# Hybrid decoder layer on eight cores: the split parts' memory as weight slots, queries of all heads in one run, scores left in PSUM, nine gather slots a table

## The chip, the cores and the metric

The kernel runs on the eight cores of one Trainium2 chip. Every core gets the same weights and computes the output of its own 64 of the 512 tokens; nothing passes between the cores. The metric is the device time of the slowest core in microseconds (us). Three runs of the kernel before gave 1229.41, 1229.94 and 1231.37 us, median 1229.94. The profile shows one further execution, of 1218.98 us, whose slowest core (core 0) has a span of 1217.3 us from its first to its last instruction.

## What is computed

One decoder layer: a layer norm of the embedding, a mixer of sixteen heads (eight gated DeltaNet heads, four stick-breaking attention heads, four heads that read 256 memory tokens), a projection by `w_out`, a residual layer norm, and a mixer over 16384 single-neuron experts (PEER). The last part is the one in which most of the change lies:

```python
def peer_ffn(h, wq, keys1, keys2, u, v):
    q = (xt @ wq).reshape(B * T, PEER_HEADS, 2, PEER_D_HALF)             # 8 heads, two halves of 128
    s1 = einsum('thd,kd->thk', q[:, :, 0], keys1)                        # 128 keys a half
    s2 = einsum('thd,kd->thk', q[:, :, 1], keys2)
    v1, i1 = top_k(s1, 16); v2, i2 = top_k(s2, 16)
    cand_s = v1[..., :, None] + v2[..., None, :]                         # 256 candidates
    top_s, pos = top_k(cand_s, 16)
    idx = take_along_axis(i1[..., :, None] * 128 + i2[..., None, :], pos)
    gate = softmax(top_s)
    act = gelu(einsum('td,thkd->thk', x, u[idx]))
    out = einsum('thk,thkd->td', gate * act, v[idx])
h = layer_norm(DEEPNORM_ALPHA * h + out, ln2_w, ln2_b)
```

Each token reads 8 x 16 rows of `u` and as many of `v`, 2048 floats each.

## The kernel before, in words

The program of a core is a row of phases, each ended by a barrier of all engines: constants, `embed`, `attention`, `delta_net`, `mix_out`, `experts`. SP issues the loads of weights, in one order written out by hand; GpSimd (POOL) issues the gathers.

**Weights come in units** of 128 x 2048 floats (1024 KB), numbered in the order in which they are used: memory, attention, DeltaNet (up to `OUT0`), 16 of `w_out` (`OUT0` to `Q0`), 16 of `peer_wq` (`Q0` to `UNITS`). A unit lies in a slot (`SLOT`); before a load, SP waits until the slot's earlier unit has been read (`wait_slot`). There are six slots in `w_raw`, and five more (`late_raw`) that exist from `mix_out` on.

**Most units of `w_out` are split** in a rounded part `hi` (ScalarE, `split_hi`, L274) and the rest `lo` (VectorE in four pieces, `split_piece`, L289), and TensorE multiplies both (`mix`, L1138). Before, the parts of `w_out` units lie in the memory of the activations' own parts `act_hi` and `act_lo`, which are done with by then, and a slot is free as soon as its unit is split.

**`delta_net`** runs the eight DeltaNet heads one after the other; TensorE fills its waits with projections for the next head and, in the last head, with `mix`. **`mix_out`** adds the last head's share, does the first layer norm on VectorE, transposes `h1`, and projects the queries of expert head 0.

**`experts`.** For each of the eight heads TensorE projects the queries (`project_queries`, L1706: 16 matmuls, `h1` as the stationary operand, 256 columns of weights moving), ScalarE copies them (L1882), TensorE transposes them (L1863), ScalarE copies again (L1884), TensorE makes the scores (L1871), ScalarE copies these to SBUF (L1890), and VectorE chooses the experts (`route`, L1924 to L1968). The 128 partitions hold the 64 tokens twice, each half doing eight of a head's sixteen experts: so a head has eight steps, the phase 64. In a step POOL gathers 128 rows of `u` and, four steps later, of `v` (L2030); VectorE takes the dot product of a `u` row with `h1` (`dot`, L1974), ScalarE the gelu of four at a time, and VectorE adds the weighted `v` row five steps later (`accumulate`, L1990). There are five slots for gathered rows of each table; a gather waits until the row five earlier has been used. At the end TensorE folds the two halves (L1876), and VectorE does the second layer norm.

## Time and profile before

| | us |
|---|---|
| median of three runs | 1229.94 |
| the profiled execution | 1218.98 |
| its span on core 0 (others 1199.0 to 1216.3) | 1217.3 |
| VectorE busy, share of the span | 796.6 (65%) |
| TensorE matmuls busy | 778.5 (64%) |
| GpSimd busy | 363.6 (30%) |
| ScalarE busy | 215.3 (18%) |
| moved by the DMAs | 243.87 MB, mean 200 GB/s |

Busy shares are means over phases with different limits, so the rows below go by stretches. The last third of the span is the expert phase, in which TensorE has little to do. A wait is put down to what ended last.

### The profile page before, as it was taken

Reading aid. Unit: us, or ns where it says so; the run is one execution under the profiler, and the core shown is the slowest. Engines: PE = TensorE matmul, PEld = TensorE weight load, DVE = VectorE, ACT = ScalarE, POOL = GpSimd, SP = SyncE. Lnnn points to the kernel's source line nnn. Section 1 sums busy time; section 2 is a strip of 40 time slices with the busy share of each in tenths; the row PEclk is TensorE's granted clock in tenths of the full one; section 3 lists DMA queues with packets and bytes.
Section 4 is the critical chain, followed back from the end, with each engine's and each line's share of the span. In section 5 each row is a group of like instructions: output and inputs, shape, how many; then the busy total and the mean of one; then the engine's idle time right before and its main releaser. Section 6 shows DMA issues by size and latency. Waiting matters only on the chain. (4 is left out here: it accounts for less than half of the span.)

```text
span 1217.3 us, 11803 instructions; the slowest of 8 cores (1199.0 to 1217.3 us)
## 1 busy us (share of the span) xinstructions
PE 778.5 (64%) x4534; PEld 645.9 (53%) x4534; DVE 796.6 (65%) x1392; ACT 215.3 (18%) x385; POOL 363.6 (30%) x238
## 2 busy tenths in 40 slices
PE   4669999999799999999999897643032030000001
PEld 2669888877688888888888574532021020000000
DVE  5891010114467676676766796288898987989778
ACT  1544121222102212022120340101011010100000
POOL 3673313331101011010100100143745635466511
PEclk9879899999799999999999999886565665555555
DMA  7638344212531231213313296999999999999994
GB/s 237 208 108 267 136 139 138 86 53 26 151 114 62 111 113 44 104 50 133 113 42 106 104 318 215 330 333 344 322 339 341 327 327 321 342 341 330 338 339 161
DMA packets 38811, 243.87 MB, mean 200 GB/s; under 512 B 4801, under 2 KB 9185, under 8 KB 9441
## 3 DMA queue, kind: packets, MB, share of 16 engines
q0 software_dynamic: 18432, 134.23, 32.6%
q1 hardware_dynamic: 16626, 107.05, 26.9%
q10 hardware_dynamic: 3696, 1.84, 0.9%
q8 instruction: 36, 0.59, 0.2%
q14 instruction: 21, 0.17, 0.1%
HBM read 242.03 MB, written 1.06 MB: 200 GB/s over the span
## 5 line engine op out<-in xcount | busy, mean ns | idle before, releaser
L1974 DVE SCALAR_TENSOR_TENSOR u_rows<-u_rows,h 128x2048 f32<-128x2048 f32 x64 | 146.4, 2290 | 49.5 <-DMA u_rows<-in_peer_u,expert 49.2
L312 PE MATMUL bank<-act_hi,w_hi 128*128 128x512 f32 x384 | 167.5, 436 | 2.1 <-PEq L165 2.1
L312 PE MATMUL bank<-act_lo,w_hi 128*128 128x512 f32 x384 | 161.7, 421 | 0.0
L312 PE MATMUL bank<-act_hi,w_lo 128*128 128x512 f32 x384 | 161.5, 421 | 0.0
L1990 DVE SCALAR_TENSOR_TENSOR acc<-v_rows,weights,acc 128x2048 f32<-128x2048 f32 (+1 forms) x67 | 150.7, 2254 | 2.2
L2030 POOL DMA_INDIRECT v_rows<-in_peer_v,expert x64 | 98.2, 1535 | 164.1 <-DVE acc L1990 151.2
L321 PEld LDWEIGHTS bank<-act_own,w_raw 128*128 128x128 f32 x768 | 122.4, 199 | 15.4 <-issue 1.7
L2030 POOL DMA_INDIRECT u_rows<-in_peer_u,expert x64 | 115.7, 1807 | 46.6 <-issue 18.9
L1863 PE MATMUL bank<-ident,q 128*128 128x128 f32 x16 | 4.8, 392 | 193.6 <-ACT q L1882 193.6
L321 PE MATMUL bank<-act_own,w_raw 128*128 128x64 f32 (+1 forms) x768 | 116.4, 268 | 1.3 <-PEq L165 1.3
L1650 POOL TENSOR_TENSOR inv_norm<-sq_sum,half_neg 128x5 f32<-128x5 f32 x8 | 9.6, 1202 | 345.6 <-DVE sq_sum L1418 345.6
L1876 PE MATMUL bank<-acc,both 128*64 128x512 f32 x8 | 5.9, 903 | 158.2 <-DVE acc L1990 158.2
L1863 PEld LDWEIGHTS bank<-ident,q 128*128 128x128 f32 x16 | 2.1, 181 | 196.8 <-ACT q L1882 196.8
L281 POOL TENSOR_TENSOR w_lo<-w_raw,w_hi 128x2048 fp32r<-128x2048 f32 (+1 forms) x18 | 77.9, 4330 | 64.1 <-ACT w_hi L274 63.9
L1876 PEld LDWEIGHTS bank<-acc,both 128*64 128x64 f32 x8 | 1.6, 211 | 161.9 <-DVE acc L1990 159.8
L312 PEld LDWEIGHTS bank<-act_hi,w_hi 128*128 128x128 f32 x384 | 74.0, 193 | 15.6 <-issue 6.1
L312 PEld LDWEIGHTS bank<-act_lo,w_hi 128*128 128x128 f32 x384 | 74.1, 193 | 10.7 <-issue 1.9
L312 PEld LDWEIGHTS bank<-act_hi,w_lo 128*128 128x128 f32 x384 | 74.0, 193 | 10.7 <-issue 1.0
L274 ACT ACTIVATE w_hi<-w_raw 128x2048 fp32r<-128x2048 f32 x33 | 62.7, 1904 | 25.9 <-DMA w_raw<-in_w_mem_kv 22.9
L1900 ACT ACTIVATE dots<-dots 128x4 f32<-128x4 f32 x16 | 3.3, 205 | 326.6 <-DVE u_rows L1974 326.6
L1706 PE MATMUL bank<-w_raw,h_t 128*128 128x256 f32 x176 | 46.3, 426 | 6.6 <-DMA w_raw<-in_peer_wq 6.6
L869 DVE COPY att_o<-bank 64x256 f32<-64x256 f32 x4 | 1.7, 417 | 72.3 <-PE bank L746 72.3
(330 smaller groups left out, 1653.0 us busy)
## 6 DMA issues: line engine op xcount, KB each, us to landing
w_raw<-in_w_gdn SPq DMA_DIRECT2D x32, 1024.0 KB, 8.8
w_raw<-in_w_att SPq DMA_DIRECT2D x16, 1024.0 KB, 10.9
w_raw<-in_w_out SPq DMA_DIRECT2D x16, 1024.0 KB, 8.8
w_raw<-in_peer_wq SPq DMA_DIRECT2D x11, 1024.0 KB, 15.5
w_raw<-in_w_mem_kv SPq DMA_DIRECT2D x8, 1024.0 KB, 9.5
late_raw<-in_peer_wq SPq DMA_DIRECT2D x5, 1024.0 KB, 13.2
w_raw<-in_mem SPq DMA_DIRECT2D x2, 1024.0 KB, 9.9
h<-in_x SPq DMA_DIRECT2D x2, 1024.0 KB
```

The lines of the kernel that those rows point to most:

```text
L274: act.activation(self.parts(c)[0], self.slot(c), ACT.Copy).then_inc(self.s_hi, 1)
L281: eng.tensor_tensor(lo[:, cols], self.slot(c)[:, cols], hi[:, cols].bitcast(F32), ALU.subtract).then_inc(self.s_lo, PIECES)
L312: mm = pe.matmul(out, w, x, start=(m == 0), stop=(m == SPLIT_MM - 1))
L321: mm = pe.matmul(out, self.slot(c)[:, k * P:(k + 1) * P], x[:, k, :], start=(k == 0), stop=(k == PLAIN_MM - 1))
L1650: pool.tensor_tensor(inv_norm[:, :], sq_sum[:, :], core.half_neg[:, :], ALU.pow).then_inc(s_inv_norm, 1)
L1706: mm = pe.matmul(core.bank[:, QUERY_BANK, 0:2 * P], h1_t[:, k, :], core.slot(c)[:, j * 2 * P:(j + 1) * 2 * P], start=(k == 0), stop=(k == ...
L1863: mm = pe.transpose(bank[:, 1, u * P:(u + 1) * P], q[:, u, :], core.ident[:, :])
L1876: pe.matmul(bank[0:OWN, 4 + d, :], core.both[:, 0:OWN], cols(acc, d), start=True, stop=True).then_inc(s_folded, 1)
L1900: act.activation(dots[:, here], dots[:, here], ACT.Gelu).then_inc(s_gelu, 1)
L1974: dve.scalar_tensor_tensor(out=x, in0=x, scalar=1.0, in1=h1[:, :], op0=ALU.mult, op1=ALU.mult, accum_out=dots[:, e:e + 1]).then_inc(s_dot, 1)
L1990: dve.scalar_tensor_tensor(out=acc[:, some], in0=v_rows[:, e % V_SLOTS, some], scalar=weights[:, e:e + 1], in1=acc[:, some], op0=ALU.mult, ...
L2030: pool.indirect_dma_start(rows[:, e % slots, :], None, dram[table], bass.IndirectOffsetOnAxis(ap=expert[:, e:e + 1], axis=0)).then_inc(lan ...
```

## The change

**Slots.** The memory of `act_hi`, `act_lo`, `w_hi` and `w_lo` gets a second name as float32 slots: four slots each in the first two, two each in the others, 18 with the six of `w_raw`. `late_raw` goes. The `lo` part of a `w_out` unit is now made in place, in the unit's own slot; the `hi` parts go round four places in `act_hi` as before. A slot with a split unit is therefore free when TensorE has used the unit, no longer when it is split. Units `OUT0+6` to `OUT0+9` go to the memory of `act_lo` once the last DeltaNet projection has read it.

**Queries.** `project_queries` now has the weights as the stationary operand and 64 columns of `h1` moving: 32 matmuls of 128x64 a head. The queries come out transposed, so one copy by ScalarE (two instructions, each writing the 64 tokens twice) stands for copy, transpose and copy. Each head's scores have a place of their own in PSUM, and VectorE reads them there.

**Gathers.** Nine slots for each table, in the slots of `peer_wq` units that have been used (and two in a new tile); the first gather into a slot waits for that unit's use.

```diff
+HI_SLOT, LO_SLOT, PART_SLOT = RAW, RAW + 4, RAW + 8
+SLOTS = RAW + 12
-QUERY_BANK, SCORE_BANK = OUT_BANK[0], (0, 3)
+QUERY_BANK = OUT_BANK[:2]
+SCORES = [(4, 0, 1), (5, 0, 2), (1, 0, 3), (6, 0, 5), (6, 1, 5), (7, 0, 7), (7, 1, 7), (0, 0, 8)]
-SLOT = [c % (EARLY if c < UNITS_MEM else RAW) for c in range(Q0 + RAW)]
-SLOT += [RAW + n for n in range(LATE_RAW)]
...
+SLOT = [c % (EARLY if c < UNITS_MEM else RAW) for c in range(OUT0 + RAW)]
+SLOT += [LO_SLOT + i for i in range(4)]
+SLOT += [SLOT[OUT0 + i] for i in range(UNITS_OUT - RAW - 4)]
...
     def wait_slot(self, sp, c):
-        before = EARLIER[c][-1:]
-        if before and IS_SPLIT[before[0]]:
+        before, n = EARLIER[c][-1:], SLOT[c]
+        if before and IS_SPLIT[before[0]] and before[0] <= OUT0:
             self.wait_split(sp, before[0])
         elif before:
-            sp.wait_ge(self.s_plain_used, ORDER[before[0]] + 1)
+            self.wait_used(sp, before[0])
+        elif n >= PART_SLOT:
+            self.wait_used(sp, OUT0)
+        elif n >= LO_SLOT:
+            sp.wait_ge(self.s_split_used, ORDER[OUT0])
+        elif n >= HI_SLOT:
+            self.wait_used(sp, MIX_SPLIT[len(MIX_SPLIT) - HI_RING + n - HI_SLOT])
...
-        mm = pe.matmul(core.bank[:, QUERY_BANK, 0:2 * P], h1_t[:, k, :], core.slot(c)[:, j * 2 * P:(j + 1) * 2 * P],
-                       start=(k == 0), stop=(k == KD - 1))
+        for u in range(2):
+            mm = pe.matmul(core.bank[:, QUERY_BANK[u], 0:OWN], core.slot(c)[:, (2 * j + u) * P:(2 * j + u + 1) * P], h1_t[:, k, 0:OWN],
+                           start=(k == 0), stop=(k == KD - 1))
...
-    U_SLOTS, V_SLOTS, V_LATE, LAG, GROUP = 5, 5, 4, 5, 4
+    U_SLOTS, V_SLOTS, V_LATE, LAG, GROUP = 9, 9, 4, 5, 4
...
+        U_PLACES = [(core.slots[LN1_SLOT + i], Q0) for i in range(2)] + [(core.slot(Q0 + i), Q0 + i) for i in range(2)]
+        U_PLACES += [(rows[:, i, :], None) for i in range(2)] + [(core.slot(Q0 + i), Q0 + i) for i in range(2, 5)]
+        V_PLACES = [(core.slot(Q0 + i), Q0 + i) for i in range(5, 14)]
...
             queries(0)
-            scores(0)
             act.preload_act_table_set("exp_and_others")
-            for h in range(PH):
-                if h + 1 < PH:
-                    queries(h + 1)
-                    scores(h + 1)
...
+            queries(1)
+            exps(0)
+            queries(2)
+            exps(1)
+            act.preload_act_table_set("gelu_and_others")
+            queries(3)
+            gelu(0)
+            queries(4)
+            queries(5)
+            gelu(1)
+            queries(6)
+            queries(7)
...
-                dve.wait_ge(s_score, h + 1)
-                top16(score, left, best, best_i, 2)
+                dve.wait_ge(s_score_mm, SCORES[h][2])
+                top16(scores(h), left, best, best_i, 2)
...
+                tile, c = places[e % len(places)]
+                if e < len(places) and c is not None:
+                    core.wait_used(pool, c)
```

SP's queue of loads, from the last units of `w_out` to the last of `peer_wq`, before (the name in brackets is the semaphore waited for: `w_lo_done` is a finished split, `w_plain_used` and `w_split_used` a unit that TensorE has used; other names there are older uses of a number):

```order
L251 DMA w_raw<-in_w_out 128x2048 [waits w_lo_done] x7
L251 DMA w_raw<-in_peer_wq 128x2048 [waits w_lo_done] x2
L1069 DMA w_raw<-in_ln_w 128x2048 [waits w_lo_done]
L1069 DMA w_raw<-in_ln_b 128x2048 [waits w_lo_done]
L251 DMA w_raw<-in_peer_wq 128x2048 [waits w_lo_done]
...
L1737 DMA keys<-in_peer_keys 128x256
L251 DMA late_raw<-in_peer_wq 128x2048 x5
L251 DMA w_raw<-in_peer_wq 128x2048 [waits w_plain_used]
L251 DMA w_raw<-in_peer_wq 128x2048 [waits w_lo_done,ln_emb_rows_scaled]
L251 DMA w_raw<-in_peer_wq 128x2048 [waits w_lo_done]
...
L251 DMA w_raw<-in_peer_wq 128x2048 [waits w_plain_used] x5
```

and now:

```order
L274 DMA act_lo_raw<-in_w_out 128x2048 [waits w_split_used] x4
L274 DMA w_raw<-in_w_out 128x2048 [waits w_lo_done]
L274 DMA w_raw<-in_w_out 128x2048 [waits w_plain_used] x2
L1092 DMA w_hi_raw<-in_ln_w 128x2048 [waits w_split_used]
L1092 DMA w_hi_raw<-in_ln_b 128x2048
L274 DMA w_lo_raw<-in_peer_wq 128x2048 [waits w_split_used] x2
L274 DMA w_raw<-in_w_out 128x2048 [waits w_split_used] x3
L274 DMA act_lo_raw<-in_peer_wq 128x2048 [waits w_split_used] x4
L274 DMA w_raw<-in_peer_wq 128x2048 [waits w_split_used] x2
L274 DMA act_hi_raw<-in_peer_wq 128x2048 [waits w_split_used]
...
L1761 DMA keys<-in_peer_keys 128x256
L274 DMA w_raw<-in_peer_wq 128x2048 [waits w_plain_used]
```

Before, five `peer_wq` units stood in the expert phase, each behind the use of an earlier one (the last row); now all but one stand in `delta_net`, ahead of the keys, and two of them ahead of the last three units of `w_out`.

POOL's queue at the first gathers of the expert phase, before (`attention_prob_t_copied` is the count of dot products here):

```order
L2030 DMA u_rows<-in_peer_u,expert 128x2048 [waits embed_rows_loaded0]
L2030 DMA u_rows<-in_peer_u,expert 128x2048 x4
L2030 DMA v_rows<-in_peer_v,expert 128x2048
L2030 DMA u_rows<-in_peer_u,expert 128x2048 [waits attention_prob_t_copied]
L2030 DMA v_rows<-in_peer_v,expert 128x2048
```

and now (`embed_weight_loaded` is the count of chosen experts, `attention_o_rstd` that of dot products):

```order
L2056 DMA w_hi_raw<-in_peer_u,expert 128x2048 [waits w_plain_used,embed_weight_loaded]
L2056 DMA w_hi_raw<-in_peer_u,expert 128x2048 [waits w_plain_used]
L2056 DMA w_lo_raw<-in_peer_u,expert 128x2048 [waits w_plain_used] x2
L2056 DMA rows<-in_peer_u,expert 128x2048
L2056 DMA act_lo_raw<-in_peer_v,expert 128x2048 [waits w_plain_used]
L2056 DMA rows<-in_peer_u,expert 128x2048
L2056 DMA w_raw<-in_peer_v,expert 128x2048 [waits w_plain_used]
...
L2056 DMA w_hi_raw<-in_peer_u,expert 128x2048 [waits attention_o_rstd]
```

The sixth `u` gather no longer waits for the first dot product, the tenth does; in its place the first gathers wait for TensorE's use of `peer_wq` units.

TensorE's queue for one head after another in the expert phase (heads 0 and 1), before:

```order
L1863 MATMUL bank<-ident,q 128x128 [waits ln_emb_rows_weighed]
L1863 MATMUL bank<-ident,q 128x128
L1871 MATMUL bank<-keys,q_t 128x128 [waits const_filled,embed_mem_weight_spread]
L1871 MATMUL bank<-keys,q_t 128x128
L1706 MATMUL bank<-w_raw,h_t 128x256 [waits w_loaded2,ln_emb_rows_weighed]
L1706 MATMUL bank<-w_raw,h_t 128x256 x7
```

and now:

```order
L1890 MATMUL bank<-keys,q_t 128x128 [waits const_filled,ln_emb_rows_weighed]
L1890 MATMUL bank<-keys,q_t 128x128
L1730 MATMUL bank<-h_t,act_lo_raw 128x64 [waits w_loaded10,ln_emb_rows_weighed]
L1730 MATMUL bank<-h_t,act_lo_raw 128x64 x15
L1730 MATMUL bank<-h_t,act_lo_raw 128x64 [waits w_loaded11]
```

The transposes are gone, and a head's unit takes sixteen narrow matmuls for eight wide ones. VectorE's queue has the same instructions in the same order as before; only what the first of them read in a head is PSUM now.

## Rows read from the trace of the kernel before

**Rows 1.** The page: DMA share in 40 slices, the gathers' queue, one issue group.

```profile
DMA  7638344212531231213313296999999999999994
...
q0 software_dynamic: 18432, 134.23, 32.6%
...
w_raw<-in_w_out SPq DMA_DIRECT2D x16, 1024.0 KB, 8.8
```

**Rows 2.** Stretches of core 0: length, each engine's busy us, PEclk, DMA share, GB/s.

```profile
660.00:700.00 40.00, 35.85 (x202) 25.57 (x201) 29.35 (x68) 11.76 (x21) 4.44 (x4) 1.00 0.23 81
700.00:781.00 81.00, 64.47 (x314) 46.54 (x313) 57.98 (x127) 20.74 (x17) 1.27 (x4) 0.91 0.87 284
740.00:760.00 20.00, 15.57 (x54) 8.79 (x53) 11.59 (x25) 1.20 (x2) 1.10 (x2) 0.89 0.56 189
781.00:1200.00 419.00, 66.17 (x260) 53.30 (x258) 353.91 (x479) 30.28 (x66) 213.90 (x128) 0.58 0.99 334
800.00:820.00 20.00, 5.60 (x26) 4.58 (x25) 15.03 (x18) 0.82 (x2) 13.31 (x8) 0.75 1.00 343
1200.00:1217.00 17.00, 5.86 (x8) 1.57 (x8) 11.90 (x19) 0.00 (x0) 0.57 (x1) 0.60 0.14 31
```

**Rows 3.** The same view, core 2, one stretch.

```profile
900.00:1000.00 100.00, 21.32 (x76) 17.09 (x76) 89.90 (x128) 8.87 (x18) 52.89 (x33) 0.59 0.99 327
```

**Rows 4.** SP in order of time: start, length, instruction, count.

```profile
692.80 27.68 SPq L251 DMA_DIRECT2D w_raw<-in_w_out  x9
723.99 4.67 SPq L251 DMA_DIRECT2D w_raw<-in_peer_wq  x2
...
769.23 0.99 SPq L251 DMA_DIRECT2D w_raw<-in_peer_wq  x2
784.10 9.34 SPq L251 DMA_DIRECT2D w_raw<-in_peer_wq  x3
```

**Rows 5.** POOL in order of time; in brackets the idle time ahead and its cause.

```profile
780.98 1.21 POOL L2030 DMA_INDIRECT u_rows<-in_peer_u,expert  x1 [11.56 <-DVE expert L1962]
...
787.47 0.94 POOL L2030 DMA_INDIRECT v_rows<-in_peer_v,expert  x1 [0.30 <-issue]
804.56 2.75 POOL L2030 DMA_INDIRECT u_rows<-in_peer_u,expert  x1 [16.14 <-DVE u_rows L1974]
```

**Rows 6.** The page's costliest groups: busy us, mean ns, idle time before, releaser.

```profile
L1974 DVE SCALAR_TENSOR_TENSOR u_rows<-u_rows,h 128x2048 f32<-128x2048 f32 x64 | 146.4, 2290 | 49.5 <-DMA u_rows<-in_peer_u,expert 49.2
L2030 POOL DMA_INDIRECT v_rows<-in_peer_v,expert x64 | 98.2, 1535 | 164.1 <-DVE acc L1990 151.2
```

**Rows 7.** The chain that ended last, in order of time: its last accumulate.

```profile
1200.85 0.76 DVE acc L1990
```

**Rows 8.** ScalarE in order of time: head 0's queries and scores.

```profile
769.26 0.38 ACT L1882 ACTIVATE q<-bank 128x256 f32<-128x256 f32 x1 [3.58 <-PEq L165]
770.17 0.38 ACT L1884 ACTIVATE q_t<-bank 128x256 f32<-128x256 f32 x1 [0.53 <-PE bank L1863]
771.36 0.39 ACT L1890 ACTIVATE score<-bank 128x256 f32<-128x256 f32 x1 [0.80 <-PE bank L1871]
```

**Rows 9.** VectorE in order of time: a copy from SBUF and from PSUM, head 0's gates.

```profile
728.94 0.29 DVE L1511 COPY inv<-inv_t 64x256 f32<-64x256 f32 x1
729.15 0.41 DVE L1513 COPY inv<-bank 64x256 f32<-64x256 f32 x1
...
790.27 0.16 DVE L1965 RECIPROCAL gate_inv<-gate_total 128x1 f32<-128x1 f32 x1 [9.61 <-ACT gate L1894]
```

**Rows 10.** TensorE in order of time: 128x64 matmuls in a run, queries, scores.

```profile
154.93 3.68 PE L321 MATMUL bank<-act_own,w_raw 128*128 128x64 f32 x32
...
770.61 0.71 PE L1871 MATMUL bank<-keys,q_t 128*128 128x128 f32 x4 [0.47 <-ACT q_t L1884]
777.93 9.59 PE L1706 MATMUL bank<-w_raw,h_t 128*128 128x256 f32 x32 [6.61 <-DMA w_raw<-in_peer_wq]
...
789.46 7.07 PE L1706 MATMUL bank<-w_raw,h_t 128*128 128x256 f32 x32
```

More of the change, by code:

```diff
@@ L183, in sem, with over @@
             return ctx.enter_context(nc.semaphore(name))
+        def over(name, other, shape, dt=F32, other_shape=None, other_dt=F32R):
+            place = -(-nc.sbuf_base // 32) * 32
+            return sb(name, shape, dt), nc.alloc_sbuf_tensor_at(other, other_shape or shape, other_dt, offset=place)
         self.ident = sb("ident", [P, P])
@@ L1017, in later @@
             return unit(h + 2, u) if h + 2 < GH else MIX_SPLIT[(K, V).index(u)]
-        MIX_SPLIT = [c for c in range(OUT0, Q0 - 1) if IS_SPLIT[c]]
         EARLY_HI = 4
@@ L1737, in _ @@
             sp.dma_start(keys[:, :, :], dram["peer_keys"].rearrange("p (s k) -> p s k", s=2)).then_inc(s_keys, 16)
-            for c in range(Q0 + RAW, Q0 + RAW + LATE_RAW):
-                core.load_unit(sp, c)
-            core.load_unit(sp, Q0 + RAW - 1)
-            sp.wait_ge(s_normed, DB)
-            for c in range(Q0 + 2, Q0 + 4):
-                core.load_unit(sp, c)
+            core.load_unit(sp, UNITS - 1)
         @block.tensor
@@ L1839, in cols, with scores @@
             return tile[:, d * COLS:(d + 1) * COLS]
-        out_rows = v_rows[0:OWN, 0, :]
+        def scores(h):
+            place, half, _ = SCORES[h]
+            return bank[:, place, half * 2 * KEYS:(half + 1) * 2 * KEYS].rearrange("p (u k) -> p u k", u=2)
+        out_rows = V_PLACES[0][0][0:OWN, :]
         @block.sync
         def _(sp):
-            for c in range(Q0 + RAW + LATE_RAW, UNITS):
-                core.load_unit(sp, c)
-            sp.wait_ge(core.s_plain_used, ORDER[UNITS - 1] + 1)
+            core.wait_used(sp, UNITS - 1)
             for tile, name in ((ln_w, "ln2_w"), (ln_b, "ln2_b")):
@@ L1858, in _ @@
                 if h:
[L1859 removed]
+                    pe.wait_ge(s_q_t, h)
                     project_queries(core, pe, h1_t, h, range(KD))
[L1861 to L1866 removed]
                 pe.wait_ge(s_q_t, h + 1)
@@ L1870, in _ @@
                 for u in range(2):
-                    mm = pe.matmul(bank[:, SCORE_BANK[h % 2], u * KEYS:(u + 1) * KEYS], q_t[:, u, :], keys[:, u, :], start=True, stop=True)
+                    mm = pe.matmul(scores(h)[:, u, :], q_t[:, u, :, :].rearrange("p a n -> p (a n)"), keys[:, u, :], start=True, stop=True)
                 mm.then_inc(s_score_mm, 1)
+            pe.wait_ge(s_read, PH)
             for d in range(DB):
@@ L1880, in queries @@
             def queries(h):
[L1881 to L1890 removed]
+                core.wait_used(act, Q0 + 2 * h + 1)
+                for u in range(2):
+                    q = bank[:, QUERY_BANK[u], 0:OWN].unsqueeze(1).to_broadcast([P, HALVES, OWN])
+                    ins = act.activation(q_t[:, u, :, :], q, ACT.Copy)
+                ins.then_inc(s_q_t, 1)
             def exps(h):
@@ L2028, in _, with gather @@
         def _(pool):
-            def gather(table, e, rows, slots, landed):
-                pool.indirect_dma_start(rows[:, e % slots, :], None, dram[table],
-                                        bass.IndirectOffsetOnAxis(ap=expert[:, e:e + 1], axis=0)).then_inc(landed[e % slots], 16)
+            def gather(table, e, places, landed):
+                tile, c = places[e % len(places)]
+                if e < len(places) and c is not None:
+                    core.wait_used(pool, c)
+                pool.indirect_dma_start(tile, None, dram[table],
+                                        bass.IndirectOffsetOnAxis(ap=expert[:, e:e + 1], axis=0)).then_inc(landed[e % len(places)], 16)
             pool.iota(iota[:, :], pattern=[[1, TOPK]], base=0, channel_multiplier=0,
@@ L2040, in _ @@
                         pool.wait_ge(s_dot, i - U_SLOTS + 1)
[L2041 removed]
+                    gather("peer_u", i, U_PLACES, s_u)
                 if i >= V_LATE:
```

105 lines of the change are left out of this document (48 added, 57 removed).

## The prediction

> **What bounds the kernel now.** I read the page's slices first: the DMA engines are nine tenths busy or more in the last sixteen of forty [rows 1]. The stretch view puts a size on it: from 781 us, when the first gather is issued [rows 5], to 1200 us the DMAs are busy 99% of the time at 334 GB/s, VectorE 353.9 of 419 us, TensorE 66 [rows 2]. Each `dot` group waits for gathered rows, 49.2 us in all [rows 6], while POOL waits 151.2 us for a free slot; so neither VectorE nor POOL sets the pace. The expert phase is a transfer of a fixed number of bytes, and it ends when the last `v` row has landed. After 1200 us the DMAs move 31 GB/s for 17 us, 0.53 MB, which is the output alone [rows 2]: the last gather landed at 1200.0, and its accumulate followed at 1200.85 [rows 7].
>
> So the questions are how many bytes are left at the first gather, when that comes, and whether the DMAs stay busy. 419.0 us at 334 GB/s are 139.9 MB. The gathers are 134.23 MB [rows 1] and the second norm's parameters 1.05 MB (2 x 512 KB), so 4.6 MB were something else: SP issues the last five `peer_wq` units at 769.23 (two) and from 784.10 to 793 (three) [rows 4], 1024 KB each [rows 1], 5.2 MB, part of it landed by 781. Meanwhile POOL, with five slots, issues six gathers by 788 and then stands 16.14 us [rows 5]; the DMAs are full all the same, since they are moving weights.
>
> Ahead of this lies room. Between 660 and 700 us the DMAs are busy 23% (81 GB/s), and from 740 to 760 56% [rows 2]: SP waits there for slots.
>
> **The change part by part.**
>
> *Slots.* The eighteen slots let SP run ahead. By the new order five units of `w_out` can go out when the last DeltaNet projection ends, inside the idle stretch of [rows 2]; before, nine were issued from 692.80 on [rows 4]. What is left from about 698 on is four units of `w_out`, the two norm vectors spread over 128 partitions and sixteen of `peer_wq`: 22 x 1.05 = 23.1 MB. From 700 to 781 the DMAs moved 284 GB/s x 81 us = 23.0 MB at a share of 0.87 [rows 2]; at a full share (327 GB/s) 23.1 MB take 71 us. Supply allows it: `w_out` units are used up at the old pace, each use frees one or two slots, and only the very last `peer_wq` unit waits for `mix_out`. All of `peer_wq` has thus landed near 770, some ten us ahead of the first gather, and no weights compete with the gathers.
>
> Bytes after the first gather: 134.23 + 1.05 = 135.28 MB, at 334 GB/s 405.0 us.
>
> *Does the mix wait for its weights?* A slot now comes free after TensorE's use, later than after the split, and two `peer_wq` units and the norm vectors go ahead of the last three `w_out` units. Ten units are in flight, one is used up every four us or so, so a load has tens of us; the five transfers ahead cost 16 us at 327 GB/s. I take 0, with 0 and 5 us as bounds (two transfers late by one slot's time).
>
> *Start of the gathers.* Head 0's path loses a copy, the transposes and the copy of the scores. From 769.26 to the score copy's start 771.36 and through it are 2.5 us [rows 8]; in their place stand two copies of half the size (at most 0.38 each), and the score matmuls of 0.71 [rows 10], together 1.4 with hand-overs: 1.1 us gained. VectorE reads the scores from PSUM in six instructions a head. Rows of before bound the price: the copy from PSUM took 0.41 us against 0.29 from SBUF [rows 9], so 0 to 0.12 each, 0.7 a head; I take 0.3. First gather at 781.0 - 0.8 = 780.2. The eight heads' 2 to 6 us fall on VectorE, whose 49.2 us of waits [rows 6] cover them.
>
> The Trainium skill speaks against this part ("VectorE: DVE Perf Modes", Rules for kernel authors): for many operations on a matmul's output it says to copy PSUM to SBUF first. By it the sum would be the same, since the 49.2 us hide the price either way; no run here shows these operations on PSUM yet.
>
> Head 0's gates waited 9.61 us for ScalarE [rows 9], which was held by head 1's queries, and those by weights that had not landed (TensorE's 6.61 us) [rows 10]. This goes, and the first dot product comes some 10 us sooner; it is worth nothing by itself, because the rows land at the DMAs' pace.
>
> *Will the DMAs start dry?* They are idle at 780 now. No row shows the time from issue to flow by itself: it is not below 0, and at most the 8.8 us in which a unit of `w_out` landed [rows 1] less the 3.14 us of its own bytes (below), 5.7, which still holds queueing behind other units; I take 2, and keep both ends. And `v` gathers wait for the use of units 5 to 13, so for heads 2 to 6 on TensorE. A head is 64 records of 128x64 (a matmul of this type shows as two); 32 took 3.68 us at the upper clock level [rows 10], so 7.4 us a head, against 7.07 before [rows 10], and about 1.5 for copies and scores: 8.9. Head 1 starts near 771, so unit 13 (head 6) is used by 771 + 6 x 8.9 = 824. The gathers ahead of the one that waits for it are 13 of `u` and 8 of `v`; at 1.05 MB / 334 GB/s = 3.14 us each they keep the DMAs busy until 782.2 + 21 x 3.14 = 848. The margin is 24 us.
>
> *End.* Flow from 782.2 for 405.0 us: the last row lands at 1187.2 instead of 1200.0, -12.8. Before, it waited 0.85 us for VectorE, which was still on earlier rows; with nine slots these are done, -0.8. What follows is unchanged.
>
> **Sum:** -12.8 - 0.8 = -13.6 us, against a profiled span of 1217.3 (its execution took 1218.98). The median shown is 1229.94, 11 us above that execution; the saved bytes are the same, so 1229.94 - 13.6 = **1216**.
>
> **The rivals.**
>
> *The queries become the bound (slower).* The narrow matmuls leave TensorE's gaps between heads, and it may fall to its lower level: the granted clock of the whole expert phase was 0.58 [rows 2], and head 1's queries, begun after 6.61 us of idling, took 9.59 us against 7.07 [rows 10]. At 1.2 GHz a head is 14.7 us plus 1.9, unit 13 comes at 771 + 6 x 14.7 + 5 x 1.9 = 869, and the DMAs have run dry since 848 less 2: 23 us lost, -13.6 + 23 = +9, 1239. It costs from a head of 12.4 us on and eats the whole gain at about 14.7. Against it: head 2, begun a few us after head 1, ran its whole 7.07 us at the upper level [rows 10].
>
> The Trainium skill has this rule ("TensorE: Matmul & The Clock Gate", A second HAM failure mode: psum-queue depth-cycling): short idling between groups of matmuls can make the clock swing between its levels. The row of head 2 does not bear it out for gaps of about two us.
>
> *The weights are not earlier after all (no change).* If SP, whose queue is in order, stands behind some slot as long as before, up to five units still fall behind 781, 3.14 us each; with all five, 1230. For it speaks that slots are freed later now; against it the count of 18 for 11.
>
> *More in flight, more bytes a second (faster still).* With nine slots a table up to eighteen gathers are queued. The best 20 us stretch had 343 GB/s [rows 2]; 135.28 MB at that rate take 394.4 us, -10.6 more: 1206. Against it: the DMAs were 99% busy with ten slots, so a deeper queue finds no idle time. The Trainium skill's "HBM Reference" (Specifications) gives some 358 GB/s for each of two cores that stream at once; by that the time would be 1189, and no stretch of these rows reaches it.
>
> *The mix waits for weights.* 5 us by the bound above: 1221, still faster.
>
> **How the numbers follow.** Chances: the forecast 0.74, the faster rate 0.08, the mix that waits 0.06, weights not earlier 0.06, queries as the bound 0.06. About 0.2% (2.5 us) can be told from no change: faster 0.88, same 0.06, slower 0.06. The forecast's own range comes from the start-up (0 to 5.7 us, so 1214 to 1220) and the rate: core 2 had 327 GB/s in one stretch of 100 us [rows 3], by which 135.28 MB take 413.7 us and the time is 1225; with a rate half-way to either end 1211 to 1221, which I take as its own range. The range reaches from 1206 (343 GB/s) to 1226; outside it lie the two rivals without gain and a rest on the fast side.
>
> **What the profile after would show.** SP's last `peer_wq` unit issued by about 755 and a dip of the DMA share just before 780; POOL's first thirteen gathers or so without the 16 us stand; a DMA share of 0.99 from 783 on with 135.3 MB until the last row lands near 1187; VectorE's waits for gathered rows still there (some 40 us or more), since it has less than 350 us of work in 405. TensorE's queries in runs of 7 to 8 us a head, done by about 835. Head 0's gates without ScalarE's wait. The forecast is wrong if the DMA share falls below 0.95 between 790 and 860, if loads of `peer_wq` stand behind 781, if `delta_net` ends later than before, or if the rate in the expert phase leaves 327 to 343 GB/s.

## The result, and the profile after

The changed kernel is slower. It took 1240.84 us against 1231.64 for the kernel before: a ratio of 1.0066, interval 1.005 to 1.0083. In a later group of runs the ratio was 1.0099 (1.0061 to 1.0137). The forecast was 1216.

In some executions cores run the phases ahead of `mix_out` at a lower clock (in the profile of the changed kernel 0.94 granted on core 4 and 0.98 on core 7 from 100 to 700 us) and start `mix_out` some 20 us late, and the ratios leave out the longest of these executions, so 1.0066 is not the quotient of the two medians. Two lengths are therefore read below from each core's trace that do not hold those phases: from the start of `mix_out`'s first matmul to the first gather, and from there to the core's last instruction.

The lines of the page that answer to [rows 1], on core 4, the slowest of the profiled execution (1241.05 us):

```profile
PEclk9877788899899999999999999555555555555555
DMA  7628341230631422314313799478999999999994
...
q0 software_dynamic: 18432, 134.23, 32.1%
```

The bytes of the gathers are the same. The DMA row has a dip (4, 7, 8) where it was full before, and the clock granted to TensorE (PEclk, in tenths of 2.4 GHz) is at half from the same slice to the end. Stretches of core 4, columns as in [rows 2]:

```profile
780.00:800.00 20.00, 18.74 (x89) 18.55 (x88) 8.36 (x35) 2.33 (x4) 0.70 (x2) 0.50 0.19 70
799.45:805.00 5.55, 5.02 (x24) 4.83 (x24) 0.49 (x3) 0.64 (x4) 4.33 (x5) 0.50 0.44 156
810.00:820.00 10.00, 9.47 (x45) 9.28 (x45) 5.34 (x20) 0.92 (x5) 0.70 (x1) 0.50 0.87 294
820.00:830.00 10.00, 10.00 (x49) 10.00 (x49) 9.94 (x11) 1.01 (x1) 3.39 (x3) 0.50 0.65 210
830.00:880.50 50.50, 48.63 (x225) 47.88 (x224) 23.85 (x47) 1.76 (x10) 18.38 (x14) 0.50 0.84 275
880.50:900.00 19.50, 15.98 (x72) 15.50 (x72) 2.23 (x4) 3.53 (x8) 7.49 (x8) 0.50 0.95 310
900.00:1222.00 322.00, 0.00 (x0) 0.00 (x0) 306.31 (x377) 17.25 (x34) 185.01 (x99) 0.50 0.99 336
```

From 900 us on the DMAs are full at 336 GB/s, as before. Between the first gather (799.45) and 900 they lose, length by idle share, 3.1 + 1.3 + 3.5 + 8.1 + 1.0 = 17.0 us (from 805 to 810 they lose nothing). TensorE is busy nearly all that time, at 1.2 GHz. Its rows, which answer to [rows 10]:

```profile
763.97 3.67 PE L1768 MATMUL bank<-w_raw,o_last 128*128 128x512 f32 x8 [1.18 <-PEq L175]
770.89 1.78 PE L1775 MATMUL bank<-ident,h 128*128 128x128 f32 x8 [3.25 <-DVE h L426]
772.46 3.51 PE L1730 MATMUL bank<-h_t,w_lo_raw 128*128 128x64 f32 x16
...
780.78 6.93 PE L1730 MATMUL bank<-h_t,w_lo_raw 128*128 128x64 f32 x32
788.96 1.22 PE L1890 MATMUL bank<-keys,q_t 128*128 128x128 f32 x4 [1.26 <-ACT q_t L1904]
789.98 13.75 PE L1730 MATMUL bank<-h_t,act_lo_raw 128*128 128x64 f32 x64
```

A head is 13.75 us of matmuls, and 15.3 from one head's first to the next head's; the forecast had 7.4 and 8.9. Head 0, inside `mix_out`, takes 19.3 us from the first transposes (770.89) to the end of its scores (790.18). Who waits for TensorE stands in POOL's rows (compare [rows 5]):

```profile
799.45 1.21 POOL L2056 DMA_INDIRECT w_hi_raw<-in_peer_u,expert  x1 [10.83 <-DVE expert L1985]
...
804.69 0.94 POOL L2056 DMA_INDIRECT rows<-in_peer_u,expert  x1 [0.30 <-issue]
819.30 0.93 POOL L2056 DMA_INDIRECT act_lo_raw<-in_peer_v,expert  x1 [13.68 <-PE bank L1730]
...
827.78 2.53 POOL L2056 DMA_INDIRECT w_raw<-in_peer_v,expert  x1 [6.30 <-PE bank L1730]
...
880.50 0.94 POOL L2056 DMA_INDIRECT w_raw<-in_peer_v,expert  x1 [4.65 <-PE bank L1730]
```

The first gather comes 35.5 us after `mix_out`'s first matmul (763.97). The first `v` gather then stands 13.68 us for a `peer_wq` unit of head 2, and so on up to unit 13 at 880.50. VectorE's waits for the gates of heads 0 to 2 (compare [rows 9]):

```profile
804.44 0.16 DVE L1988 RECIPROCAL gate_inv<-gate_total 128x1 f32<-128x1 f32 x1 [5.30 <-ACT gate L1909]
819.74 0.16 DVE L1988 RECIPROCAL gate_inv<-gate_total 128x1 f32<-128x1 f32 x1 [4.29 <-ACT gate L1909]
897.67 0.16 DVE L1988 RECIPROCAL gate_inv<-gate_total 128x1 f32<-128x1 f32 x1 [37.32 <-ACT gate L1909]
```

And what ScalarE did during the last of them:

```profile
880.27 0.45 ACT L1904 ACTIVATE q_t<-bank 128x128 f32<-128x128 f32 x2 [14.76 <-PE bank L1730]
895.57 0.45 ACT L1904 ACTIVATE q_t<-bank 128x128 f32<-128x128 f32 x2 [14.86 <-PE bank L1730]
897.32 0.22 ACT L1909 ACTIVATE gate<-gate 128x16 f32<-128x16 f32 x1
```

ScalarE takes head 2's exponential only after the copies for heads 6 and 7, each of which waits for a slow head: VectorE stands 37 us. The loads did what was forecast. SP's rows (compare [rows 4]):

```profile
758.79 0.65 SPq L274 DMA_DIRECT2D act_hi_raw<-in_peer_wq  x1
...
767.67 0.33 SPq L274 DMA_DIRECT2D w_raw<-in_peer_wq  x1
```

All but the last unit of `peer_wq` are issued by 760 us, the last at 767.67, and the DMA share of 0.19 between 780 and 800 shows that little is left when the gathers begin. The chain's end, to [rows 7], 21 us later than there, of which 14 were lost before `mix_out` (its first matmul came at 763.97, in the profile before at 749.84):

```profile
1222.22 0.76 DVE acc L2013
```

### The profile page after: what moved, and what is told of

It is laid out like the page before. It is cut to its first block and busy times, and to the rows that moved or that the text cites. A ratio compares the mean times of both kernels' runs of the same rounds, so it can differ in the third digit from the quotient of the medians.

```text
span 1239.3 us, 12263 instructions; the slowest of 8 cores (1212.4 to 1239.3 us)
## 1 busy us (share of the span) xinstructions
PE 834.6 (67%) x4774; PEld 715.3 (58%) x4774; DVE 801.0 (65%) x1392; ACT 209.8 (17%) x377; POOL 367.2 (30%) x238
## 5 line engine op out<-in xcount | busy, mean ns | idle before, releaser
L336 PE MATMUL bank<-act_hi,w_hi 128*128 128x512 f32 x384 | 170.5, 444 | 2.1 <-PEq L175 2.1
L345 PEld LDWEIGHTS bank<-act_own,w_raw 128*128 128x128 f32 x768 | 126.1, 206 | 15.4 <-issue 1.7
L345 PE MATMUL bank<-act_own,w_raw 128*128 128x64 f32 (+1 forms) x768 | 120.4, 275 | 1.3 <-PEq L175 1.3
L336 PEld LDWEIGHTS bank<-act_hi,w_hi 128*128 128x128 f32 x384 | 76.2, 199 | 15.6 <-issue 6.3
L2013 DVE SCALAR_TENSOR_TENSOR acc<-w_raw,weights,acc 128x2048 f32<-128x2048 f32 x35 | 82.2, 2349 | 1.0
L2056 POOL DMA_INDIRECT w_raw<-in_peer_v,expert x35 | 60.6, 1730 | 48.1 <-PE bank L1730 20.5
L1997 DVE SCALAR_TENSOR_TENSOR act_lo_raw<-act_lo_raw,h 128x2048 f32<-128x2048 f32 x21 | 48.0, 2287 | 10.3 <-DMA act_lo_raw<-in_peer_u,expert 10.2
L2056 POOL DMA_INDIRECT act_hi_raw<-in_peer_v,expert x21 | 38.5, 1834 | 42.7 <-DVE acc L2013 22.4
L2013 DVE SCALAR_TENSOR_TENSOR acc<-act_hi_raw,weights,acc 128x2048 f32<-128x2048 f32 x21 | 49.3, 2348 | 0.8
L336 PE MATMUL bank<-mem_hi,w_hi 128*128 128x256 f32 x128 | 40.0, 312 | 10.7 <-DVE mem_lo L628 6.9
L1524 DVE TENSOR_TENSOR inv_t<-inv_t,bank 128x512 f32<-128x512 f32 x40 | 27.5, 688 | 30.3 <-PE bank L1221 30.1
## 6 DMA issues: line engine op xcount, KB each, us to landing
w_raw<-in_w_gdn SPq DMA_DIRECT2D x32, 1024.0 KB, 10.1
w_raw<-in_peer_wq SPq DMA_DIRECT2D x6, 1024.0 KB, 15.6
act_lo_raw<-in_w_out SPq DMA_DIRECT2D x4, 1024.0 KB, 11.6
```

The costliest lines, as they stand in the source:

```text
L336: mm = pe.matmul(out, w, x, start=(m == 0), stop=(m == SPLIT_MM - 1))
L345: mm = pe.matmul(out, self.slot(c)[:, k * P:(k + 1) * P], x[:, k, :], start=(k == 0), stop=(k == PLAIN_MM - 1))
L1524: dve.tensor_tensor(inv_t[:, :], inv_t[:, :], bank[:, 5, :], ALU.add).then_inc(s_xt, 1)
L1997: dve.scalar_tensor_tensor(out=x, in0=x, scalar=1.0, in1=h1[:, :], op0=ALU.mult, op1=ALU.mult, accum_out=dots[:, e:e + 1]).then_inc(s_dot, 1)
L2013: dve.scalar_tensor_tensor(out=acc[:, some], in0=V_PLACES[e % V_SLOTS][0][:, some], scalar=weights[:, e:e + 1], in1=acc[:, some], op0=ALU. ...
L2056: pool.indirect_dma_start(tile, None, dram[table], bass.IndirectOffsetOnAxis(ap=expert[:, e:e + 1], axis=0)).then_inc(landed[e % len(place ...
```

## Experiments

Each group of runs shares a chip and that chip's runs of the kernel before. The lengths are medians of the eight cores, in us: A from `mix_out`'s first matmul to the first gather, B from there to the core's last instruction. B differs by some 8 us between chips, so it is compared within a group.

| group | kernel | ratio to before (interval) | A | B |
|---|---|---|---|---|
| first | before | | 30.5 | 434.3 |
| first | changed | 1.0066 (1.005 to 1.0083) | 35.4 | 439.5 |
| 2 | 128 columns | 0.9872 (0.9822 to 0.9923) | 29.5 | 429.7 |
| 2 | old queries | 0.9878 (0.9808 to 0.9948) | 30.2 | 429.3 |
| 2 | before, narrow queries | 1.0045 (1.0006 to 1.0083) | 35.9 | 436.0 |
| 2 | exponential early | 1.0072 (1.0028 to 1.0116) | 35.4 | 445.4 |
| 3 | 128 columns in head 0 alone | 0.9992 (0.9962 to 1.0021) | 29.7 | 427 or 441 |
| 3 | five slots, narrow | 1.0107 (1.0058 to 1.0155) | 35.5 | 438.1 |
| 3 | five slots, 128 columns | 0.9936 (0.9902 to 0.997) | 29.6 | 429.1 |
| 3 | half the products | 0.9898 (0.9859 to 0.9937) | 29.6 | 428.6 |
| 4 | 128 columns, second norm early | 0.9841 (0.9795 to 0.9887) | 29.5 | 417.2 |
| 4 | 128 columns | 0.9878 (0.9837 to 0.9919) | 29.3 | 421.7 |
| 4 | five slots, narrow, exponentials first | 1.0009 (0.9974 to 1.0044) | 35.5 | 431.3 |
| 5 | five slots, narrow, queries spread | 0.9973 (0.9955 to 0.999) | 35.4 | 425.0 |
| 5 | 128 columns | 0.9918 (0.9887 to 0.9949) | 29.2 | 423.1 |
| 5 | changed | 1.0099 (1.0061 to 1.0137) | 35.5 | 438.5 |

**128 columns moving.**

```diff
-            mm = pe.matmul(core.bank[:, QUERY_BANK[u], 0:OWN], core.slot(c)[:, (2 * j + u) * P:(2 * j + u + 1) * P], h1_t[:, k, 0:OWN],
+            mm = pe.matmul(core.bank[:, QUERY_BANK[u], 0:P], core.slot(c)[:, (2 * j + u) * P:(2 * j + u + 1) * P], h1_t[:, k, :],
```

> The changed kernel, but each query matmul moves all 128 columns of h1 (both copies of the 64 tokens) where it moved 64; the copies behind it read the same 64 columns as before, so the output is the same. Theory (the narrow matmuls hold TensorE at its lower level, a head then takes 15.3 us, and the first gathers wait for units that are used late): if twice the columns bring the granted clock back to 1.0, a head takes 8 to 9 us, the first gather comes some 5 us earlier, the DMA share between 800 and 900 us rises from 0.72-0.87 to 0.98, and the time is 1240.8 - 5 - 17 = about 1218 (1214 to 1222). If the clock stays at 1.2 GHz, twice the columns make a head longer, not shorter: a 128x128 product took 0.61 us there (two in 1.22), 32 of them up to 19.5 us, and the time goes to about 1240.8 + 7 x 4 x 0.7 = 1250 to 1260. Rival A (ScalarE's order, which puts head 2's exponential behind the queries of heads 6 and 7 and stops VectorE for 37 us, is the cost): it follows the head's length too, so it does not part from the theory here. Rival B (gathers into used weight slots, nine a table, are dear by themselves, whatever the queries take): no change, 1236 to 1242.

Measured 0.9872. TensorE in order of time on its slowest core, core 7:

```profile
755.64 1.32 PE L1775 MATMUL bank<-ident,h 128*128 128x128 f32 x8 [3.25 <-DVE h L426]
756.98 3.59 PE L1730 MATMUL bank<-h_t,w_lo_raw 128*128 128x128 f32 x16
...
760.84 1.95 PE L1730 MATMUL bank<-h_t,w_lo_raw 128*128 128x128 f32 x16
...
768.61 7.31 PE L1730 MATMUL bank<-h_t,act_lo_raw 128*128 128x128 f32 x64
```

Two stretches of the same core:

```profile
780.00:800.00 20.00, 18.93 (x167) 18.55 (x166) 18.20 (x47) 2.69 (x8) 14.96 (x11) 1.00 0.90 271
...
803.00:1186.00 383.00, 25.75 (x199) 24.99 (x197) 327.64 (x425) 21.55 (x45) 192.75 (x115) 0.54 0.99 332
```

Here too the engine comes out of the same wait (3.25 us) and does its first sixteen records in 3.59 us, at a granted clock of 0.55. The next sixteen take 1.95, at 1.00: the clock has risen to 2.4 GHz, where in the narrow form it stayed at 0.50. A head then takes 7.31 us and the whole gain is there. The same kernel ran in two more groups.

> The wide form (128 columns moving) once more, beside the one with the second norm's vectors loaded early: 0.985 to 0.992 of the kernel before.

> The wide form (128 columns moving), beside the other two on one chip: 0.985 to 0.992 of the kernel before.

They gave 0.9878 and 0.9918. The changed kernel beside the last one:

> The changed kernel as it is, beside the wide form on one chip: 1.004 to 1.009 of the kernel before; from the first gather to the end 10 us longer than the wide form, and the first gather 5 to 6 us later.

Measured 1.0099, with A 6.3 us and B 15.4 us longer than with 128 columns: all three are larger than I put them, A and the ratio by a little, B by half.

**The queries as before, all else changed.** The transposes and the second copy come back with them.

```diff
-        for u in range(2):
-            mm = pe.matmul(core.bank[:, QUERY_BANK[u], 0:OWN], core.slot(c)[:, (2 * j + u) * P:(2 * j + u + 1) * P], h1_t[:, k, 0:OWN],
+        mm = pe.matmul(core.bank[:, QUERY_BANK[0], 0:2 * P], h1_t[:, k, :], core.slot(c)[:, j * 2 * P:(j + 1) * 2 * P],
...
```

> The changed kernel with the queries made as before: h1 stationary, 256 columns of weights moving, ScalarE's copy, two transposes, a second copy; scores, slots, gathers and ScalarE's order stay as changed. Theory: a head takes 7.1 to 9.6 us of matmuls plus about 2.2 for copies, transposes and scores, so the last unit is used by 770 + 7 x 10 = 840, POOL no longer stands at the units, the DMA share stays at 0.98 from about 785 on, and the time is 1214 to 1222. Rival A: the same, since head 2's exponential comes earlier as well. Rival B (the slots and the nine gathers are dear by themselves): 1236 to 1242, with POOL still waiting or the DMA share still below 0.9 between 800 and 900 us.

Measured 0.9878, as with 128 columns; so the slots and the nine gathers are not dear by themselves. On core 7 a head took 8.58 us at a granted clock of 0.81. One head of its TensorE:

```profile
788.09 8.58 PE L1729 MATMUL bank<-w_raw,h_t 128*128 128x256 f32 x32
```

The stretch around it:

```profile
780.00:840.00 60.00, 54.55 (x213) 43.51 (x212) 41.59 (x89) 5.50 (x15) 34.09 (x26) 0.81 0.99 324
```

Even at that clock the last head is done by 843 us, in time.

**The narrow queries alone, in the kernel before.** The edit is the one to `project_queries` in the change's diff, with the single copy.

> The kernel before with the new queries alone (weights stationary, 64 columns moving, one copy written twice); slots, five gather slots a table, score copies and the order of the rest as before. Theory: TensorE falls to 1.2 GHz in the queries here too, a head takes about 14 us; head 0 lies on the path to the first gather and costs about 5 us (19.1 us from the first transposes to the scores against 13.6), later heads have 40 us and more each until VectorE needs them. The time is 1231.6 + 3 to 6 = 1235 to 1238. Rival B (the narrow queries are harmless, the slots make the loss): 1229 to 1232, or a little below for the saved copies.

Measured 1.0045, that is 5.5 us of 1222.3. A is 5.4 us above that of the kernel before (30.5, on another chip), as much as the time grew; so little is left for B. Head 1 in TensorE's rows of core 4:

```profile
776.08 13.89 PE L1707 MATMUL bank<-h_t,w_raw 128*128 128x64 f32 x64 [1.96 <-DMA w_raw<-in_peer_wq]
```

So the narrow form costs head 0's five us in the kernel before as well; the rest of the loss does not appear there, where no gather waits for a unit of `peer_wq`.

**Head 2's exponential ahead of the queries of heads 6 and 7.**

```diff
             gelu(1)
+            act.preload_act_table_set("exp_and_others")
+            exps(2)
+            act.preload_act_table_set("gelu_and_others")
             queries(6)
...
```

> The changed kernel with one thing moved on ScalarE: head 2's exponential (with its two table loads) stands ahead of the queries of heads 6 and 7, no longer behind them. Rival A (VectorE's stop of 37 us for that exponential is the cost): the stop goes and the time falls by 15 us or more, to 1220 to 1226. Theory (the DMAs' dry time comes from POOL's first gathers, which wait for TensorE's use of the units in order): the stop on VectorE shrinks to under 10 us, but the DMA share between 800 and 880 us stays at 0.7 to 0.87, the end is set by the same bytes, and the time stays within 4 us of the changed kernel's, 1236 to 1243.

Measured 1.0072, like the changed kernel; B is 15.7 us over that of 128 columns on the same chip, for the changed kernel it is 15.4 (group 5). VectorE's stop on core 2 shrank to 8.6 us, and the DMAs still ran dry. VectorE's row:

```profile
849.96 0.16 DVE L1992 RECIPROCAL gate_inv<-gate_total 128x1 f32<-128x1 f32 x1 [8.58 <-ACT gate L1909]
```

The stretch with the least transfer:

```profile
800.00:820.00 20.00, 18.93 (x88) 18.55 (x88) 16.27 (x17) 2.46 (x8) 8.61 (x6) 0.50 0.57 195
```

The 37 us stop, the most striking wait of the profile, was worth nothing while POOL stood for the units.

**128 columns in head 0 alone.**

```diff
+        n = OWN if h else P
...
```

> Times as on the chip of the last runs, where the kernel before takes 1222 and the changed kernel stands at 1.0066 of it, 1230. The changed kernel with 128 columns moving in head 0's queries alone; heads 1 to 7 keep 64. Two ways, both under the theory that narrow matmuls go with the lower level. If they only fail to raise the clock, and do not lower it, the level that head 0 has reached lasts through heads 1 to 7, a head takes about 8.5 us, and the time is that of the wide form, 1207 to 1211. If the clock falls again under them, only head 0's own 5.4 us (19.1 against 13.6 from the first transposes to the scores) come back, the DMA share of 0.7 to 0.87 stays, and the time is 1230 - 5 = 1225 (1222 to 1228).

Measured 0.9992: neither of the two, since the cores of one execution went different ways. Span and mean clock of two cores:

```profile
core 0: 1215.7 us, clock 0.796
...
core 3: 1195.3 us, clock 0.824
```

TensorE on core 3, heads 1 and 7:

```profile
758.76 7.26 PE L1731 MATMUL bank<-h_t,act_lo_raw 128*128 128x64 f32 x64
...
810.00 5.33 PE L1731 MATMUL bank<-h_t,act_hi_raw 128*128 128x64 f32 x32
```

TensorE on core 0, heads 1 and 2:

```profile
762.67 12.20 PE L1731 MATMUL bank<-h_t,act_lo_raw 128*128 128x64 f32 x64
...
776.42 13.75 PE L1731 MATMUL bank<-h_t,act_lo_raw 128*128 128x64 f32 x64
```

Both cores leave head 0 at 2.4 GHz (a granted clock of 1.00 while its last products run). On core 3 the narrow heads run at that pace up to head 6, and the clock falls in head 7 (810.00). On core 0 it falls in head 1 and stays down. Cores 1 and 4 went as core 0 (12.16 and 12.35 us for head 1); the other five kept the upper level, four of them for six narrow heads, core 7 for four. B is 427 to 430 us on these five and 441 to 444 on those three: 14 us, in one execution of one program. So B goes with the level and not with the form of the matmuls, and the narrow form can run at either level. And at the upper level 64 columns took 7.26 us where 128 took 7.31: the narrow form saves nothing there. The weight loads beside these matmuls are busy 18.55 of 20 us in the 128-column rows above; each loads 128 columns and takes 192 ns in both forms. That they set the pace is likely by this, but no run changes the loads alone.

**Half of the query products.** Every second slice of the contraction is left out, so other experts are chosen, and as many rows are gathered.

```diff
+        if k % 2:
+            continue
...
```

> The changed kernel with half of the query products left out (every second slice of the contraction of all eight heads), so other experts are chosen; as many rows are gathered. The matmuls stay narrow. Theory: the clock stays at 1.2 GHz, but a head takes about 6.9 + 1.5 = 8.4 us, as long as the wide form's, so the gathers' waits go and head 0 is no longer late: 1206 to 1212 with a granted clock of 0.5 in the whole expert phase. Rival (the lower clock itself, or what brings it, costs the rest of the phase something): 1215 or more.

Measured 0.9898. A head of core 1 on TensorE:

```profile
768.64 6.93 PE L1732 MATMUL bank<-h_t,act_lo_raw 128*128 128x64 f32 x32
```

A stretch of that core:

```profile
800.00:820.00 20.00, 16.87 (x77) 16.30 (x76) 11.90 (x10) 0.89 (x4) 15.22 (x11) 0.50 1.00 336
```

With heads of 8.5 us the gain is there at a clock of 0.50: the low level costs through the heads' length, and nothing else of size shows.

**Five gather slots.** First with 128 columns.

```diff
...
-    U_SLOTS, V_SLOTS, V_LATE, LAG, GROUP = 9, 9, 4, 5, 4
+    U_SLOTS, V_SLOTS, V_LATE, LAG, GROUP = 5, 5, 4, 5, 4
...
-        V_PLACES = [(core.slot(Q0 + i), Q0 + i) for i in range(5, 14)]
+        V_PLACES = [(rows[:, 1, :], None)] + [(core.slot(Q0 + i), Q0 + i) for i in range(2, 6)]
```

> The changed kernel with 128 columns moving and five gather slots a table (in units of heads 0 to 2 and the new tile). Theory: the gain is that of the weights loaded ahead of the first gather, so five slots keep it: within 3 us of nine slots with 128 columns, 1206 to 1212. Rival (more rows in flight are what gains): 5 us or more slower than that, 1214 or above, with dry stretches of the DMAs in the places where POOL waits for a dot product or an accumulate.

B is 429.1. Nine slots with heads as short (half the products, on the same chip) gave 428.6, and nine slots with 128 columns 429.7 on another chip: the number of slots gains nothing that these runs show. The ratio, 0.9936, is somewhat higher, in overlapping intervals. Then the same slots with narrow queries, to take POOL's waits for late units away:

> The changed kernel with its narrow queries, but five gather slots a table, which lie in the units of heads 0 to 2 and in the new tile, and head 2's exponential ahead of the queries of heads 6 and 7 (with five slots VectorE's stop for it would reach the gathers). Theory: the heads still take 15.3 us at 1.2 GHz, but POOL no longer waits for the units of heads 3 to 6, so the DMA share is back at 0.95 or more from about 815 us on; what is left is head 0's 5 us and the gain of the early weights: 1222.3 - 13.6 + 5.4 = 1214 (1210 to 1218). Rival (slow or busy TensorE costs in another way than by the gathers' waits for units; or fewer slots let the DMAs run dry): 1222 to 1230, with the DMA share below 0.9 between 820 and 880.

This missed: the ratio is 1.0107. It also holds time lost ahead of `mix_out`, which two cores of the profiled execution began some 20 us after the others, so I go by B. B stayed at 438.1, 9 us over the wide form. POOL's first long stand on core 0:

```profile
803.37 2.74 POOL L2060 DMA_INDIRECT w_hi_raw<-in_peer_u,expert  x1 [15.51 <-DVE w_hi_raw L2001]
```

The stretches of that core in which the DMAs move least:

```profile
800.00:805.00 5.00, 5.00 (x24) 5.00 (x25) 4.82 (x6) 1.33 (x2) 1.63 (x1) 0.50 0.57 239
805.00:810.00 5.00, 5.00 (x26) 5.00 (x25) 5.00 (x7) 0.00 (x0) 4.39 (x3) 0.50 0.51 177
```

POOL now stands for the first dot product, and that stood behind head 1's gates, whose exponential stood on ScalarE behind the queries of head 2. With the exponentials of heads 0 and 1 each moved one step ahead, besides that of head 2:

```diff
+            exps(0)
             queries(1)
-            exps(0)
+            exps(1)
             queries(2)
-            exps(1)
```

> The narrow queries with five gather slots a table as in the run before, and on ScalarE the exponentials of heads 0, 1 and 2 each ahead of the queries that stood before them. In that earlier run POOL stood 15.5 us for the first dot product, which stood behind the exponential of head 1 (behind the queries of head 2), and the DMAs were at 0.5 between 800 and 810 us. Theory now (a head of 15.3 us reaches the gathers by two ways, the units' use and ScalarE's order): with both taken away the first dot product starts some 8 us earlier against the first gather, the dry stretch shrinks to 2 us or none, and from the first gather to the end it is 431 to 434 us against 438 in that run and 427 to 431 with 128 columns; head 0's five us stay. Rival (slow heads cost in a third way): 437 us or more again.

B was 431.3, but 421.7 for the wide form on that chip: still 9.6 over, which is the rival's side, since I had compared with another chip. VectorE on core 4, for head 2's gates:

```profile
846.09 0.16 DVE L1992 RECIPROCAL gate_inv<-gate_total 128x1 f32<-128x1 f32 x1 [11.90 <-ACT gate L1909]
```

The DMAs behind it:

```profile
850.00:855.00 5.00, 5.00 (x25) 5.00 (x25) 4.90 (x5) 0.00 (x0) 3.05 (x2) 0.50 0.00 0
```

The first dry stretch is nearly gone, but head 2's exponential now stood behind the queries of head 5. So all of ScalarE's order was changed, one head's queries after each exponential:

```diff
...
             for h in range(2, PH):
...
                 exps(h)
...
+                if h + 2 < PH:
+                    queries(h + 2)
...
                 for g in range(GROUPS * (h - 1), GROUPS * h):
                     gelu(g)
```

> Narrow queries and five gather slots a table, as in the two runs before of that kind, and on ScalarE the queries of heads 4 to 7 spread out, one head after each exponential from head 2's on, so that no exponential and no gelu stands behind a query that is not made yet (head 3's stand ahead of the second gelu group). In the run before, head 2's exponential stood behind the queries of head 5, VectorE 11.9 us for it, and the DMAs were at 0.57 and 0.00 between 845 and 855 us. Theory: a head of 15.3 us reaches the gathers by the units' use and by ScalarE's order and by nothing else; with both gone the DMA share is 0.97 or more from 810 us on, and from the first gather to the end it is at most 4 us longer than in the wide form beside it; the first gather stays 5 us late. Rival (slow heads cost in a third way): 7 us or more longer than the wide form, as in the two runs before.

B is 425.0 against 423.1 for the wide form: 1.9 us, as expected, with heads of 15.3 us at 1.2 GHz. A stretch of core 4 with narrow heads in all of it:

```profile
820.00:840.00 20.00, 19.46 (x92) 19.28 (x91) 19.32 (x39) 2.04 (x5) 9.92 (x7) 0.50 1.00 343
```

A stays 6 us late, and the ratio, 0.9973, is 0.0055 over the wide form's, 6.8 us of 1232. So, apart from head 0's own delay, slow heads reach the gathers by two ways, the units' use and ScalarE's order, and no third way of more than some 2 us is left.

**The second norm's vectors early.** In the wide form, the 1.05 MB are loaded into the new tile ahead of the first gather; seven `u` slots.

```diff
-        ln_w, ln_b = (core.slot(Q0 + i)[0:OWN, :] for i in (14, 15))
+        ln_w, ln_b = (rows[0:OWN, i, :] for i in range(2))
...
-            core.wait_used(sp, UNITS - 1)
```

> The wide form (128 columns moving) with the second norm's two vectors (1.05 MB over 64 partitions) loaded at the start of the expert phase into the new tile, while the DMAs stand at a share of 0.3 to 0.4 before the first gather; seven slots for u rows instead of nine, nine for v. Theory (the gather stretch is bytes at 334 GB/s, so each MB that is moved ahead of the first gather is worth 3.1 us): from the first gather to the end about 3 us less than in the wide form beside it, in most cores, and the time 2 to 4 us less. Rival (the end is set by VectorE or by the rows' latency): no change within 1 us.

B fell by 4.5 us (417.2 against 421.7), the median by 5.9; the forecast of about 3 (2 to 4 for the time) had the sign, and both came out larger. At 0.9841 (0.9795 to 0.9887) this is the lowest ratio of all that ran, in an interval that overlaps that of 128 columns beside it.

## Why the prediction was wrong

**The step that failed is the head's length, under "Will the DMAs start dry?"** The 7.4 us came from a row of matmuls of 128x64 at the upper level [rows 10], and the chance of the lower level was put at 0.06, because head 2 of the kernel before ran at the upper one. That head was of the form with 256 columns. The row of narrow matmuls stood in `attention`, right behind matmuls with 512 moving columns that ran at the upper level, and told the duration at that level, not that the level would be there. The profile of before held a warning that I read too lightly: the first queries after a wait were slow (9.59 us, [rows 10]). Head 0 of both kernels stands right behind such a wait, in `mix_out`, and the kernel before shows what happened there (core 0):

```profile
756.76 1.97 PE L1757 MATMUL bank<-ident,h 128*128 128x128 f32 x8 [3.25 <-DVE h L402]
758.57 3.78 PE L1706 MATMUL bank<-w_raw,h_t 128*128 128x256 f32 x8
...
762.71 1.89 PE L1706 MATMUL bank<-w_raw,h_t 128*128 128x256 f32 x8
```

The first eight records ran at a granted clock of 0.50, the next eight at 1.00: the upper level was not found there but gained, by 256 columns, and no row told whether 64 would gain it too.

The sum with what was measured on core 4: 17.0 us of dry time where 2 were put, so 15.0 more; the first gather 5.0 us later (35.5 against 30.5) where 0.8 earlier was put, so 5.8 more; -13.6 + 15.0 + 5.8 = +7.2. The ratio 1.0066 is +8.1. The rival "the queries become the bound" named this mechanism and its place; it put 1.2 GHz at 16.6 us a head (15.3 measured), the dry time at 23 (15 more than the forecast), and left out that head 0 itself stands ahead of the first gather.

The Trainium skill ("TensorE: Matmul & The Clock Gate", What's actually happening) ties the granted rate to how busy TensorE has been of late. Taken by the busy time of the profile, the heads would by that have come up to the upper level, and the time would be the forecast's. The rows of the changed kernel do not bear it out: busy 18.74 of 20 us, and a granted clock of 0.50.

**Point by point.**
- *Weights early, bytes, rate:* right. The last loads are issued ahead of the first gather, the DMA share dips just before it (0.19), and the later rate is 336 GB/s. Moving 1.05 MB more gave 4.5 us.
- *Mix does not wait for its weights:* right; from 560 to 755 us the list of TensorE's waits on core 7 of the changed kernel names no DMA.
- *First gather 0.8 us earlier:* right at the upper level (A 29.2 to 29.5 for 30.5), 5 us late at the lower.
- *Reading scores from PSUM, 0.3 us a head:* too much, if anything. The same instruction of before, from SBUF, and of the changed kernel, from PSUM:

```profile
772.45 0.28 DVE L1927 FIND_INDEX8 best_i<-best,score 128x8 uint32<-128x128 f32 x1
...
790.91 0.29 DVE L1950 FIND_INDEX8 best_i<-best,bank 128x8 uint32<-128x128 f32 x1
```

  The Trainium skill's advice to copy first where many operations follow ("VectorE: DVE Perf Modes", Rules for kernel authors) would have bought 0.01 us an instruction here.
- *Head 0's gates no longer wait for ScalarE:* wrong. 9.61 us became 5.30, and 4.29 and 37.32 for heads 1 and 2. I read ScalarE's new order as lists of instructions, and did not ask what each waits for.
- *Start-up of 2 us:* with 128 columns the first 5 us after the first gather ran at a share of 0.29, so 3.5 us, inside the bounds.
- *VectorE still waiting 40 us for rows:* wrong in the changed kernel, where it waits some 16 us for rows and is busy 306 of the 322 us from 900 on; it makes up for its stop.
- *The gain, -13.6:* with the level as assumed (128 columns) the ratios 0.9872, 0.9878 and 0.9918 are -15.6, -14.8 and -10.1 us. By the lengths, 128 columns are 21.7 us below the changed kernel (group 5) and that is 10.1 above the kernel before (first group), so -11.6. Apart from the one term the sum held within this spread.

What stays open: why the narrow form does not gain the upper level in head 0, and why, once there, five cores kept it and three did not.

## What to carry to other kernels

A duration read at one clock level holds for that level alone. Look in the rows for the level that the new instruction will find, do not take for granted that it will gain or keep another, and price the step at both. Fewer moving columns need not shorten a matmul (here, with a weight load for each, they did not), and a wait that is the longest in the profile (37 us) can be worth nothing while another stands beside it. Where buffers come free by another engine's progress, that engine's pace becomes part of the transfer's path, and so does the order of every engine between them.
